# Last attention of a two-block fp32 kernel: first scores and transposes between the value slots, and the last value slot in two halves

## The diff under test

On TensorE the first pair's scores move from before the fourth value slot to before the third. Behind the third slot now stand the transposes of head 0 and the scores of the second pair, and both are left out of the first round of `woven_heads`. The fourth slot is written out with its halves in the outer loop: the 12 matmuls that end the first 512 columns (banks 4 and 6) come first and signal `values_first`, the 12 for the other 512 columns follow and signal `slot_used`. In the round of pair 2, head 3 times values moves ahead of the transposes of head 4. ScalarE takes the upper part of head 0, the zeros beside the values, the split of slot `G_V + 5` and the exponentials of head 2 ahead of the first `values_out`, and the second `values_out` moves into the round of pair 1. VectorE moves the lower parts of slots `G_V + 4` and `G_V + 5` behind the divisions and behind the maxima of the second pair, and in the round of pair 1 takes the lower part of head 3 before the divisions of heads 4 and 5. No work is added or left out.

```diff
--- before.py
+++ after.py
@@ -249,7 +249,7 @@
         rope_g, rot_step, rot_done, kr_done, ukv_row = (sem("rope_g"), sem("rot_step"), sem("rot_done"), sem("kr_done"),
                                                         sem("ukv_row"))
         rope_a, rope_b, ev_tr, bias_step = sem("rope_a"), sem("rope_b"), sem("ev_tr"), sem("bias_step")
-        out_done = sem("out_done")
+        out_done, values_first = sem("out_done"), sem("values_first")
 
         block = ctx.enter_context(nc.Block())
 
@@ -758,11 +758,6 @@
                         act.wait_ge(ev_tr, 3 + n + 1)
                         nc.scalar.activation(kreg[0:B_QK, BW * c:BW * c + BW], ps[0:B_QK, b, :], ACT.Copy,
                                              scale=B_QK ** -0.5).then_inc(bank_read[b], 1)
-                if values_out:
-                    hi(G_V + 5)
-                    queries_keys(name, 2)
-                    act.wait_ge(slot_used, G_V + 4)
-                    values_out(0)
                 def rows_upper(i):
 
                     act.wait_ge(at_t, n0 + i + 1)
@@ -770,27 +765,41 @@
                         act.wait_ge(at_v, n0 + i - 1)
                     nc.scalar.activation(unit_hi[i % 2][:, PT], bank(2), ACT.Copy).then_inc(at_h, 1)
 
+                if values_out:
+                    queries_keys(name, 2)
+                    rows_upper(0)
+                    act.wait_ge(slot_used, G_V + 3)
+                    zeros_beside_values((p_hi, p_lo))
+                    hi(G_V + 5)
+                    exponentials(name, 2)
+                    act.wait_ge(values_first, 1)
+                    values_out(0)
+                    exponentials(name, 3)
                 for u in range(PAIRS):
-                    rows_upper(2 * u)
+                    ahead = u == 0 and values_out
+                    if not ahead:
+                        rows_upper(2 * u)
                     if u:
                         output_upper(u - 1)
-                    if u + 1 < PAIRS:
+                    if u == 1 and values_out:
+                        act.wait_ge(slot_used, G_V + 4)
+                        values_out(1)
+                    if u == 1:
+                        rows_upper(2 * u + 1)
+                    if u + 1 < PAIRS and not ahead:
                         exponentials(name, 2 * u + 2)
-                    rows_upper(2 * u + 1)
-                    if u + 1 < PAIRS:
+                    if u != 1:
+                        rows_upper(2 * u + 1)
+                    if u + 1 < PAIRS and not ahead:
                         exponentials(name, 2 * u + 3)
                     if u == 0:
                         if name == "att2":
                             act.wait_ge(at_q, 1)
-                        if values_out:
-                            zeros_beside_values((p_hi, p_lo))
                         if name == "att2":
                             queries_keys(name, 2)
                             hi_half(G_EVO + 1, 0)
                             hi_half(G_EVO + 1, 1)
 
-                    if u == 0 and values_out:
-                        values_out(1)
                     if u + 3 < PAIRS:
                         if name == "att2":
                             for b, n in ((6, USES["ev_a"][6] + 1),) if u == 0 else (fill_read("q", u - 1), fill_read("k", u - 1)):
@@ -1278,7 +1287,7 @@
                 if name == "att2":
                     latent_keys_in((4, 5))
                 if name == "att3":
-                    lo(G_V + 5)
+                    lo(G_V + 4)
                 for u in range(PAIRS):
                     rows_lower(name, 2 * u, 2)
                     if u:
@@ -1286,9 +1295,14 @@
                     if u + 1 < PAIRS:
                         maxima(name, 2 * u + 2)
                         maxima(name, 2 * u + 3)
+                    if u == 0 and name == "att3":
+                        lo(G_V + 5)
+                    if u == 1:
+                        rows_lower(name, 2 * u + 1, 2)
                     if u + 1 < PAIRS:
                         divided(name, 2 * u + 2)
-                    rows_lower(name, 2 * u + 1, 2)
+                    if u != 1:
+                        rows_lower(name, 2 * u + 1, 2)
                     if u == 0 and name == "att2":
                         latent_keys_in((6, 7))
                     if u + 1 < PAIRS:
@@ -1778,8 +1792,7 @@
                 nc.vector.scalar_tensor_tensor(out=halves, in0=halves, scalar=-(HD ** -0.5) if i < 4 else 1.0,
                                                in1=beside, op0=ALU.mult, op1=ALU.mult).then_inc(qk_rows, 1)
                 lo(G_QK + i + 3)
-            for i in range(2):
-                lo(G_V + i + 3)
+            lo(G_V + 3)
             woven_heads("att3")
             residual(4, 4, G_ODO + 4)
             norm_lower("n_ffn2b", p_hi, p_lo)
@@ -2066,11 +2079,14 @@
                         ins.then_inc(slot_used, 1)
 
                 for u in range(PAIRS + 1):
-                    if u < PAIRS:
+                    ahead = u == 0 and name == "att3"
+                    if u == 2:
+                        head_times_values(2 * u - 1)
+                    if u < PAIRS and not ahead:
                         rows_transposed(name, 2 * u, 2, USES[name][2] + 2 * u)
-                    if u:
+                    if u and u != 2:
                         head_times_values(2 * u - 1)
-                    if u + 1 < PAIRS:
+                    if u + 1 < PAIRS and not ahead:
                         pair_scores(name, u + 1)
                     if u == 0 and name == "att2":
                         latent_transposes((6, 7))
@@ -2390,10 +2406,21 @@
                     rows_of_roots("rb_qk", 2, 4)
             for b in range(4, 8):
                 free(b, USES["v"][b])
-            for i in range(4):
-                if i == 3:
+            for i in range(3):
+                if i == 2:
                     pair_scores("att3", 0)
-                to_rows(G_V + i, 2, p_pair, 2 * i, 4, 2, BW, i == 0, i == 3)
+                to_rows(G_V + i, 2, p_pair, 2 * i, 4, 2, BW, i == 0, False)
+            rows_transposed("att3", 0, 2, USES["att3"][2])
+            pair_scores("att3", 1)
+            r = (G_V + 3) % R
+            pe.wait_ge(lo_ready[r], (G_V + 3) // R + 1)
+            for m in range(2):
+                for t in range(T):
+                    for k in range(2):
+                        at, c0 = S * (6 + k) + P * t, D * k + BW * m
+                        ins = three_passes(bank(4 + 2 * t + m), (whi[:, r, c0:c0 + BW], wlo[:, r, c0:c0 + BW]),
+                                           [a[:, at:at + P] for a in p_pair], False, False, k == 1)
+                ins.then_inc(slot_used if m else values_first, 1)
             woven_heads("att3")
             transpose_sum("n_ffn2b", "od_out", 4)
             ffn2("ffn2b", 1, G_F2B, "n_ffn2b")
```

## The program it belongs to

```python
def neighbourhood_attention(h, w_qkv, rpb, w_out):
    q, k, v = jnp.split(h @ w_qkv, 3, axis=-1)      # 16 heads of 64
    ...
    def one(args):
        qblk, iblk, rblk, cblk = args
        kg = jnp.take(k, iblk, axis=2)
        vg = jnp.take(v, iblk, axis=2)
        bias = rpb[:, rblk, cblk].astype(jnp.float32)
        sc = jnp.einsum('bhqd,bhqkd->bhqk', qblk, kg).astype(jnp.float32) * scale + bias[None]
        p = jax.nn.softmax(sc, axis=-1).astype(vg.dtype)
        return jnp.einsum('bhqk,bhqkd->bhqd', p, vg)
    ...
    return o @ w_out

h = h + neighbourhood_attention(hn, od_w_qkv[i], od_rpb[i], od_w_out[i])
h = h + sq_relu_mlp(rmsnorm(h, norm_ffn[layer]), ffn_w_up[layer], ffn_w_down[layer])
```

## Where the time went without the edit

| | |
|---|---|
| median of 3 runs | 1187.89 us (1187.63 to 1189.92) |
| the profiled execution's own time | 1190.51 us |
| its span in the profile | 1188.4 us |
| mean granted TensorE clock | 0.988 |
| busy share: PE / DVE / ACT / POOL | 97% / 71% / 52% / 41% |
| value slots and first scores | 922.3 to 945.2 us |
| last attention up to the last output product | 945.2 to 998.0 us |

### One profiled run, no edit

How to read it: one execution, slowest core, us unless ns; L and a number is a source line. 1 busy time by engine, 2 the same in 40 slices (tenths; PEclk the granted TensorE clock), 3 DMA queues, 4 the chain that set the end, 5 groups by cost and what they waited for, 6 DMA issues and landing times.

```text
span 1188.4 us, 19024 instructions
## 1 busy us (share of the span) xinstructions
PE 1150.7 (97%) x7297; PEld 1038.7 (87%) x7297; DVE 842.3 (71%) x1066; ACT 613.6 (52%) x829; POOL 482.8 (41%) x411
## 2 busy tenths in 40 slices
PE   6999999997999999999998999999999999999997
PEld 6999999886999999999897888888888788888885
DVE  5688988983676688888788775665666576655655
ACT  6544434564554554455567764444454577434443
POOL 1699997997200222331323628880010355000000
PEclk9999999998999999999999999999999999999999
DMA  8555555552266465555343277555555403655550
GB/s 292 177 180 181 194 170 196 178 195 88 72 198 204 158 199 189 178 175 204 119 163 109 72 198 249 196 180 198 190 165 189 171 25 127 210 178 187 200 177 36
DMA packets 142616, 201.06 MB, mean 169 GB/s; under 512 B 3236, under 2 KB 123044, under 8 KB 142556
## 3 DMA queue, kind: packets, MB, share of 16 engines
q1 hardware_dynamic: 141312, 195.83, 49.7%
q0 software_dynamic: 912, 3.17, 1.2%
q10 hardware_dynamic: 332, 1.25, 0.3%
HBM read 199.20 MB, written 1.05 MB: 169 GB/s over the span
## 4 chain that ended last, share of the span: by engine, by line
PE 81%; POOL 7%; DVE 6%; ACT 3%; issue 2%; DMA 1%; ACTq 0%; SPq 0%; POOLq 0%; DVEq 0%
PE ps L1827 55%; PE ps L1867 13%; PE ps L1870 6%; POOL work L542 3%; PE ps L1945 3%; POOL misc L546 3%; DVE wlo L1131 1%; PE ps L2007 1%; ACT whi L637 1%; DVE work L1391 1%; PE ps L1866 1%; DMA raw<-in_w_in 1%; PE ps L1995 1%; DVE ps L1339 1%; ACT ps L724 0%
## 5 line engine op out<-in xcount | busy, mean ns | idle before, releaser
L1131 DVE TENSOR_TENSOR wlo<-raw,whi 128x2048 fp32r<-128x2048 f32 (+2 forms) x165 | 380.1, 2304 | 151.4 <-ACT whi L637 151.4
L637 ACT ACTIVATE whi<-raw 128x2048 fp32r<-128x2048 f32 (+2 forms) x180 | 341.3, 1898 | 198.4 <-PE ps L1827 188.4
L1827 PE MATMUL ps<-p_parts,whi 128*128 128x256 f32 x1616 | 293.5, 284 | 2.1 <-DVE p_parts L1157 2.1
L1867 PE MATMUL ps<-p_parts,whi 128*128 128x512 f32 x832 | 291.0, 398 | 1.7 <-DVE p_parts L1157 1.7
L1827 PEld LDWEIGHTS ps<-p_parts,whi 128*128 128x128 f32 x1616 | 254.0, 193 | 3.3 <-issue 1.9
L1827 PE MATMUL ps<-p_parts,wlo 128*128 128x256 f32 x808 | 229.5, 284 | 0.0
L1870 PE MATMUL ps<-p_parts,wlo 128*128 128x256 f32 x728 | 204.3, 281 | 0.0
L1867 PEld LDWEIGHTS ps<-p_parts,whi 128*128 128x128 f32 x832 | 151.6, 188 | 31.6 <-issue 1.6
L469 POOL TENSOR_TENSOR wlo<-raw,whi 128x2048 fp32r<-128x2048 f32 x14 | 65.1, 4647 | 229.1 <-ACT whi L637 229.1
L1827 PEld LDWEIGHTS ps<-p_parts,wlo 128*128 128x128 f32 x808 | 155.8, 193 | 0.0
L1827 PE MATMUL ps<-whi,q_hi 128*128 128x512 f32 x380 | 148.6, 391 | 1.4 <-DVE q_lo L1544 1.4
(11 more groups left out here) (302 smaller groups left out, 1828.3 us busy)
## 6 DMA issues: line engine op xcount, KB each, us to landing
raw<-in_w_in SPq DMA_DIRECT2D x36, 1024.0 KB, 4.9
raw<-in_w_up SPq DMA_DIRECT2D x22, 1024.0 KB, 5.0
raw<-in_up_a SPq DMA_DIRECT2D x16, 1024.0 KB, 5.5
raw<-in_down_a SPq DMA_DIRECT2D x16, 1024.0 KB, 5.0
raw<-in_up_b SPq DMA_DIRECT2D x16, 1024.0 KB, 5.4
raw<-in_down_b SPq DMA_DIRECT2D x16, 1024.0 KB, 4.9
raw<-in_od_w_qkv SPq DMA_DIRECT2D x12, 1024.0 KB, 5.2
raw<-in_w_down SPq DMA_DIRECT2D x11, 1024.0 KB, 4.7
```

The lines of the kernel that those rows point to most:

```text
L637: nc.scalar.activation(whi[:, g % R, 0:n], raw[:, g % R, 0:n], ACT.Copy).then_inc(hi_ready, 1)
L1131: nc.vector.tensor_tensor(wlo[:, g % R, 0:n], raw[:, g % R, 0:n], whi[:, g % R, 0:n].bitcast(F32), ALU.subtract).then_inc(lo_ready[g % R], 1)
L1827: ins = nc.tensor.matmul(dst, lhs, rhs, start=first and n == 0, stop=last and n == 2)
L1867: ins = nc.tensor.matmul(dst, whi[:, r, at], p_parts[:, :, S * k:S * k + S], start=k == 0, stop=k == KD - 1)
```

## A guess before measuring

TensorE was taken as the limit except behind the last value slot, where 6.3 us were lost; less 2.1 us still exposed, 4.2 us saved should reach the end: predicted 1183.9 us, range 1182.3 to 1187.3 us.

## Timing with the edit

| | before | after |
|---|---|---|
| median | 1188.63 us (8 runs) | 1185.54 us (8 runs) |
| range | 1187.63 to 1189.92 us | 1183.79 to 1186.17 us |
| span of the profiled execution | 1188.4 us | 1183.8 us |
| first value matmul to first residual add, profiled | 922.25 to 998.04: 75.8 us | 921.94 to 993.36: 71.4 us |

The account below looks back on a forecast made before the run.

Parts of the forecast that it names:

- 6.3 us lost before: In the 18 us behind the last value slot: 2.9 us TensorE idle plus 3.4 us withheld by the clock, about 6.3 us.
- 2.1 us left after: Waits still exposed after the change: 0.9 us, about 0.3 us each for two others, and some 0.6 us; 2.1 in all.
- The waits left: TensorE idle 0.9 us for bank 2 behind head 1's transposes; head 3 and fourth pair's scores about 0.3 us each.
- the 0.6 us added for rounding and the second half of the values: Some 0.6 us of the 2.1 us left exposed, for rounding and the second half of the value outputs.
- the prediction's way to a slower kernel: VectorE late for second pair's scores, TensorE waits 2.3 us, clock falls twice: 10.6 us lost, 1192.2 us; slower 0.05.
- 3.4 us counted as lost to the clock: Behind the last value slot, granted clock 0.81 withholds 0.19 x 18 = 3.4 us of full-speed TensorE work.
- 2.9 us of idle time: TensorE idle 2.19 + 0.67 = 2.9 us in the 18 us behind the last value slot before the change.
- The other branch of the prediction: Clock merely falls as before: 3.4 us of the saving go, time 1187.1 us; no separate chance given.
- The reason given for the clock staying up: With TensorE's idle time thinned out behind the last value slot, the clock was expected to stay up.
- the 0.74 us ahead of head 0 times values: TensorE's second wait, 0.74 us, counted to the first heads' round trip through ScalarE's copy and VectorE's subtraction.

## Afterwards

### Why the prediction was right, and where its reasoning failed

**The main cause.** The change gains because the round trips of the first heads (TensorE transposes, ScalarE copies for 0.60 us, VectorE subtracts for 0.69 us, GpSimd makes the operand parts of the values) pass while TensorE works on the last value slot. Before the change they stood behind it, with too little for TensorE to do. With the old order and TensorE kept active by added matmuls, the clock at full speed throughout the stage, it took 75.26 us from the first value matmul to the first residual add; with the new order, also at full clock, it took 71.42 us. That is 3.8 us with no clock in it, where the measured gain is 3.9 us (2.7 to 5.0). The two traces also show where it arises. Head 2's transposes come 2.5 us nearer to the first value matmul (26.38 us behind it instead of 28.84): that is the round trips and the earlier values. Head 3's come another 1.1 us nearer (28.59 instead of 32.15). In the old order ScalarE copied out the second half of the values (950.99 us, 1.24 us long) and split another pair's queries and keys before it took head 2's upper part (952.74 us); in the new order that half follows head 2's (950.00 behind 949.01 us). This second part is read from the timelines; no run has it alone. By head 4 the difference is 3.9 us (31.93 and 35.81), and it stays so. Another 0.3 us came from the earlier attention, which shares the reordered code.

**Order and halves, each alone.** The last value slot in two halves, in the old order, gave a ratio of 1.0001 (0.9992 to 1.0009) and a profiled stage of 74.8 us instead of 75.8: GpSimd was busy with the third pair's queries and keys until 948.16 us and could not use the earlier values. The new order with the slot whole gave 0.9989 (0.9979 to 0.9999) and a stage of 73.1 us: TensorE waited 2.31 us for the parts of the values. Both together gave 0.9967 and 71.4 us. So the order carries the larger part, 2.7 of the 4.4 us in the traces, and the halves take another 1.7 us off once the order is there.

**The size came out through two errors that cancel.** The sum was 6.3 us lost before, less 2.1 us left after, 4.2 us saved (from the 1187.89 us measured for the kernel before at that time it gives 1183.7, where the forecast says 1183.9). The profiled stage became 4.4 us shorter, the kernel 3.9 us by the ratio. The measured 1185.5 us is 1.6 us above the forecast; 0.7 us of it is that the kernel before came out at 1188.63 us over eight runs. The waits left were put too high: 0.71 us came for 0.9 ahead of head 2's transposes, 0.35 for 0.3 ahead of the fourth pair's scores, none ahead of head 3's transposes, where 0.3 was expected, and 0.31 ahead of head 6's, which was not named: 1.4 us in all, and the 0.6 us added for rounding and the second half of the values did not appear. The loss before was put too high by as much, 6.3 us for about 5.7, as the next paragraph works out. That the two errors balance is luck. Ahead of the last value slot, where the prediction's way to a slower kernel had TensorE wait 2.3 us, it did not wait at all: it was busy for all of 922 to 945 us.

**The step that failed: 3.4 us counted as lost to the clock.** The prediction took the granted clock of 0.81 over 18 us as 0.19 x 18 = 3.4 us of time and put it beside 2.9 us of idle time. As a sum of TensorE's capacity that is nearly right (a part of the low stretch was idle time and is counted twice), as a price it is not. With matmuls added in the waits the clock was at 1.00, and head 2's transposes still began 28.84 us behind the first value matmul instead of 28.85; the whole stage became 0.5 us shorter. The round trips set the pace, and a TensorE at half speed filled waits that a fast one spends idle: the wait ahead of head 4's transposes was 0.58 us at the low clock and 0.93 us at full clock. As an estimate from the two stages, the waits of the old order at full clock are 75.26 - 71.42 + 1.4 = 5.2 us, and the low clock adds 0.5 us: 5.7 us lost, of which the clock is a tenth. The sum came near because the change removed those waits, idle or slow. The other branch of the prediction, that a fall of the clock "as before" takes 3.4 us off the gain, rests on the same mistaken price; no run of the changed order had a fall within this stage in its profile, so its price there stays open.

**The reason given for the clock staying up does not hold.** The prediction argued that the clock would stay up because the idle time is thinned out. In the profile of the new kernel it stayed at 1.00, but it also did so across 2.31 us of idle time in one piece (new order, whole slot) and across 2.22 us (second pair's scores behind the slot). It fell in the two profiles of the old order: in the kernel before during the second of two waits of 1.22 and 0.74 us, and in the kernel with the halves alone behind 0.80 and 1.18 us. And it does not fall in every execution. In the earlier attention the new kernel and the one with the new order and the whole slot run the same code and wait alike, 1.60 and 0.71 us; one kept its clock and the other did not. The rows are of the one that did not (waits in brackets), then its window from 646 to 650 us with the clock at 0.50 (third number from the end), and last the same window of the new kernel with 1.00:

```profile
643.79 0.66 PE L2020 MATMUL ps<-ident,work 128*128 128x128 f32 x4 [1.60 <-DVE p_parts L1240]
...
645.88 0.80 PE L2008 MATMUL ps<-p_parts,q_hi 64*128 64x256 f32 x4 [0.71 <-DVE work L1234]
```

```profile
646.00:650.00 4.00, 4.00 (x23) 3.76 (x24) 2.91 (x5) 2.27 (x8) 3.20 (x3) 0.50 0.00 0
```

```profile
646.00:650.00 4.00, 3.48 (x29) 3.02 (x30) 3.19 (x7) 2.80 (x11) 3.22 (x3) 1.00 0.00 0
```

So a single profile tells what the clock did in that execution and not what a pattern of waits does to it. The profiled execution of the kernel before, on which the 3.4 us rested, had a mean granted clock of 0.988; of 31 other executions of the same kernel 22 had 0.991 or more, which is 3.6 us less withheld over the whole span (an estimate, 0.003 of 1188 us). Whether the clock fell in this stage in those is not recorded. The Trainium skill, page "TensorE: Matmul & The Clock Gate", section "Part 1: The HAM clock gate", says that a hardware block sets the clock by how busy TensorE has been recently. The kernel with added matmuls, at 1.00 in its one profile, is in line with that, but as the same waits ended both ways, no run here shows that the added matmuls kept the clock up.

**GpSimd's share of the old wait.** The prediction counted the 0.74 us ahead of head 0 times values to the round trip through ScalarE and VectorE; the rows of the kernel before name "issue". These rows of its timeline show the real releaser:

```profile
944.36 2.29 DVE L1131 TENSOR_TENSOR wlo<-raw,whi 128x2048 fp32r<-128x2048 f32 x1 [0.91 <-ACT whi L637]
...
945.01 2.22 POOL L453 TENSOR_TENSOR q_lo<-qreg,q_hi 128x256 fp32r<-128x256 f32 x1 [11.68 <-ACT q_hi L687]
...
947.20 0.71 POOL L453 TENSOR_TENSOR q_lo<-kreg,q_hi 128x256 fp32r<-128x256 f32 x1
...
948.33 0.72 POOL L453 TENSOR_TENSOR q_lo<-vreg,q_hi 128x256 fp32r<-128x256 f32 x1
```

GpSimd's lower part of the values ends at 949.05 us and TensorE starts at 949.16; in the kernels with the slot whole and with the halves alone it starts 0.09 and 0.10 us behind the end of the same instruction. The same kind of subtraction takes 2.22 us while VectorE subtracts a whole weight slot beside it, and 0.71 us otherwise. The Trainium skill, page "SBUF — State Buffer", section "SBUF: two separate sides", says that a VectorE instruction with two SBUF inputs and a GpSimd instruction that reads SBUF take one pair of ports in turn, each for its whole instruction; the trace agrees, since the long one begins 0.65 us into VectorE's 2.29 us and ends 0.58 us behind them. The new order takes this contention off the path: the third pair's queries and keys are split while TensorE is still on the value slots, with one piece stretched to 2.79 us and nobody waiting for it.

### What to carry to other kernels

Where a dependent chain across engines begins right behind a long independent stretch of matmuls, begin the chain before the last piece of that stretch; then look which engine's queue becomes the next gate, because here the earlier order alone (0.9989) left a wait of 2.31 us for GpSimd's parts, and the earlier values alone (1.0001) met a busy GpSimd; together they gave 0.9967. A low granted clock in a stretch full of waits is no price by itself: before counting it, ask when the next matmul could start at full clock, or look in a profile with the clock up whether anything starts earlier. A fall of the clock in one profile may be missing in the next execution of the same code. Where helper code serves more than one stage, compare those stages too. Where the rows say "issue", look for the instruction of another engine that ended just before.

### What the runs showed of the hardware that I had not expected

- Waits of 2.31 and 2.22 us in one piece left the granted clock at 1.00, while pairs of waits of about 1 us (1.22 and 0.74; 0.80 and 1.18) came with a stretch at 0.50. These are single profiled executions.
- The same code with the same waits (1.60 and 0.71 us, in the earlier attention) came with a granted clock of 0.50 from 645.3 us on in one profiled execution and of 1.00 in another. With the old order it was the same: 1.00 in the kernel before, 0.50 from 646 to 648 us in the kernel with only the halves.
- The stretch at the low clock differs in length for similar waits: in the kernel before the granted clock was at half from about 948.8 to 955.6 us, in the one with only the halves from about 949.7 to 953.2 us.
- Half the clock on TensorE for 6.8 us, 3.4 us of it withheld, cost about 0.5 us in the last attention, where the engines around it set the pace, and 1.25 us in the earlier one: from the transposes at 643.8 us to the first value matmul it is 923.21 - 643.79 = 279.42 us with the fall and 278.17 us without, the same code in both.
